# Order of the weight transfers in a projection: adaLN chunks 9 to 11 ahead of the u slab

**Trace summary.** How to read it: one execution, slowest core, us unless ns; L and a number is a source line. 1 busy time by engine, 2 the same in 40 slices (tenths; PEclk the granted TensorE clock), 3 DMA queues, 4 the chain that set the end, 5 groups by cost and what they waited for, 6 DMA issues and landing times.

```text
span 967.6 us, 11960 instructions
## 1 busy us (share of the span) xinstructions
PE 789.9 (82%) x4890; PEld 467.8 (48%) x4890; DVE 278.7 (29%) x693; ACT 153.2 (16%) x324; POOL 166.9 (17%) x258
## 2 busy tenths in 40 slices
PE   2499999999689679676689994499999999999900
PEld 2295688888355355555434554343443444344300
DVE  3633223200012222575313635411111111111028
ACT  1321000000022233313221210000101010000123
POOL 1324100000593000165600000100000000000053
PEclk9878999999655979788899975599999999999955
DMA  9950376700920621709152239667698999999552
GB/s 324 380 181 29 137 223 236 266 4 2 378 107 12 254 83 37 300 3 377 30 162 88 94 126 341 251 238 270 236 397 306 402 401 395 402 399 395 215 196 92
DMA packets 83134, 212.17 MB, mean 219 GB/s; under 512 B 3516, under 2 KB 9948, under 8 KB 80997
## 3 DMA queue, kind: packets, MB, share of 16 engines
q1 hardware_dynamic: 70118, 181.46, 50.9%
q0 software_dynamic: 5472, 19.16, 5.7%
q10 hardware_dynamic: 7488, 10.77, 3.0%
HBM read 197.18 MB, written 17.86 MB: 222 GB/s over the span
## 4 chain that ended last, share of the span: by engine, by line
PE 74%; DVE 8%; DMA 6%; POOL 5%; issue 3%; SPq 3%; ACT 2%; ACTq 0%; POOLq 0%; DVEq 0%
PE ps L2285 17%; PE ps L2288 11%; PE ps L1941 6%; PE ps L1933 6%; PE ps L2195 5%; PE ps L1813 5%; DMA toeplitz<-g_d 3%; PE ps L1902 3%; PE ps L1974 3%; PE ps L1972 3%; PE ps L1992 2%; PE ps L1826 2%; SPq L531 2%; DMA ring<-in_w_out 1%; PE ps L2035 1%
## 5 line engine op out<-in xcount | busy, mean ns | idle before, releaser
L2285 PE MATMUL ps<-ering,xgT 128*128 128x512 f32 x256 | 115.1, 605 | 2.5 <-ACT xgT L801 1.7
L2285 PEld LDWEIGHTS ps<-ering,xgT 128*128 128x128 f32 x256 | 48.6, 194 | 63.4 <-issue 60.1
L2288 PE MATMUL ps<-ering,xgT 128*64 128x512 f32 x320 | 70.7, 595 | 1.2 <-ACT xgT L801 1.2
L1941 PE MATMUL ps<-hT,ring 128*32 128x136 f32 x1024 | 63.1, 424 | 0.0
L1933 PE MATMUL ps<-hT,ring 128*128 128x272 f32 x256 | 59.2, 393 | 0.0
L1941 PEld LDWEIGHTS ps<-hT,ring 128*32 128x32 f32 x1024 | 52.1, 128 | 10.5
L2285 PE MATMUL ps<-ering,aT 128*128 128x512 f32 x128 | 56.2, 593 | 0.0
L768 POOL DMA_INDIRECT xg<-h_d,gidx x13 | 12.3, 949 | 242.8 <-PE ps L1813 210.0
L1933 PEld LDWEIGHTS ps<-hT,ring 128*128 128x128 f32 x256 | 48.5, 190 | 10.3 <-issue 0.4
L1974 PE MATMUL ps<-toeplitz,const 128*128 128x128 f32 (+3 forms) x64 | 32.5, 598 | 25.2 <-DMA toeplitz<-g_d 25.2
L1826 PE MATMUL ps<-ring,silu_c 128*32 128x128 f32 x768 | 27.8, 310 | 24.7 <-DMA ring<-in_ada_w 24.7
(11 more groups left out here) (436 smaller groups left out, 1161.0 us busy)
## 6 DMA issues: line engine op xcount, KB each, us to landing
ering<-in_w_gate SPq DMA_DIRECT2D x16, 2048.0 KB, 17.4
ering<-in_w_up SPq DMA_DIRECT2D x16, 2048.0 KB, 17.4
ering<-in_w_down SPq DMA_DIRECT2D x16, 2048.0 KB, 20.8
ring<-in_ada_w SPq DMA_DIRECT2D x12, 2048.0 KB, 13.1
ring<-in_cache_k SPq DMA_DIRECT2D x8, 1792.0 KB, 10.5
ring<-in_cache_v SPq DMA_DIRECT2D x8, 1792.0 KB, 11.5
ring<-in_w_in SPq DMA_DIRECT2D x4, 2048.0 KB, 22.3
y_d<-ysb ACTq DMA_DIRECT2D x26, 256.0 KB, 6.1
```

The source lines that it names most:

```text
L1941: ins = mm(out[32 * j:32 * j + 32, N4 * i:N4 * (i + 1)], r[:, c0:c0 + 32], hT[:, k, j::TDEC], start=k == 0, stop=k == KD - 1, tile_positio ...
L2285: return mm(out, lhsT=lhs, rhs=ering[slots[0]][:, cols], start=k == 0, stop=k == n - 1)
L2288: ins = mm(out[c, :], lhsT=lhs[:, c], rhs=ering[slot][:, cols], start=k == 0, stop=k == n - 1, tile_position=(0, HT_ * half))
```

**Starting point.**

| what | value |
|---|---|
| time, median of 3 (lowest to highest) | 966.4 us (965.74 to 970.36) |
| the profiled execution: its own time / its span | 969.46 us / 967.6 us |
| TensorE (PE) busy | 789.9 us, 82% of the span |
| DMA mean over the span | 219 GB/s |
| chain that ended last: PE / DVE / DMA | 74% / 8% / 6% |
| of the chain, u slab (L1941) / q and k slabs (L1933) | 6% / 6% |
| of the chain, Toeplitz rows by DMA | 3% |

**Task.**

```python
mod = jnp.einsum('nd,de->ne', jax.nn.silu(c), ada_w) + ada_b   # ada_w: 1024 x 6144
sh1, sc1, g1, sh2, sc2, g2 = [m[:, None, :] for m in jnp.split(mod, 6, axis=-1)]
h = rmsnorm(x, norm1_g) * (1 + sc1) + sh1
z = jnp.einsum('ntd,de->nte', h, w_in)                         # w_in: 1024 x 2048, columns q | k | v | u
...
att = ...    # attention on q, k, v, with cached keys and values for the sample tokens
ssm_y, hT_re, hT_im = s5_branch(u, ...)
...
x = x + g1 * jnp.einsum('nte,ed->ntd', mixed, w_out)
h2 = rmsnorm(x, norm2_g) * (1 + sc2) + sh2
x = x + g2 * hier_moe(h2, ...)
```

**Patch.** The ring's order is changed so that the adaLN chunks 7 to 11 all come right behind the k slab and the u slab is the last item of the projection. TensorE multiplies the chunks 9 to 11 after the k slab and ahead of the u slab, and ScalarE copies them out at the same place. Nothing else differs.

```diff
 RING_ORDER = ([("ada", c) for c in range(N_EARLY)]
               + [("win", V_), ("ada", 4), ("win", Q_), ("ada", 5), ("ada", 6), ("win", K_)]
-              + [("ada", 7), ("ada", 8), ("win", U_)] + [("ada", c) for c in range(9, N_ADA)])
+              + [("ada", c) for c in range(7, N_ADA)] + [("win", U_)])
...
-        late = {3: (5, 6), 7: (7, 8), 11: tuple(range(9, N_ADA))}
+        late = {3: (5, 6), 7: tuple(range(7, N_ADA))}
...
-        for kind, late in ((Q_, (5, 6)), (K_, (7, 8)), (U_, range(9, N_ADA))):
+        for kind, late in ((Q_, (5, 6)), (K_, range(7, N_ADA)), (U_, ())):
```

**After the run.** Slower: a run takes 0.83% more time than it did.

The changed kernel takes 975.18 us (median of 5, 974.47 to 976.68), the kernel before beside it 967.06 us (965.74 to 970.36). The ratio is 1.0083, with a 95% interval of 1.0061 to 1.0104: slower by 8.1 us (5.9 to 10.1). In the 29 executions beside the changed kernel and its variants the kernel before took 957.43 to 971.88 us, always less than any of the five of the changed kernel. Ratios count only executions in the faster state (within 1.5% of the fastest of their kernel) and medians all; two of the profiles, of the kernel before with two transfers cut and with matmuls added, are of slower ones. The profiled execution took 975.17 us, with a span of 973.3 us.

A forecast was written before the change was run, and what follows sets the result against it. TensorE was taken to set the time where the change acts. u's delay of 14.6 us, less 5.3 (tail) and 6 (Toeplitz wait), plus 4 (clock), gave about 7 us slower: 973 us, between 962 and 983.

The forecast's parts named there:

- u's delay: Between the k slab's and u slab's products: TensorE waits, u starts near 193 us instead of 178.24, 14.6 us later.
- The 5.3 us from the tail: Ahead of the decode bias product: the last three adaLN chunks, 5.33 us, leave the tail after the u product.
- The clock's 4 us on the u product: In the u product: the wait for its slab probably lowers the granted clock, lengthening u by about 4 us.
- The 6 us from the Toeplitz wait: Before the score stage: fewer megabytes ahead of the Toeplitz rows, wait 7 to 8 us instead of 13.84, about 6 saved.
- The way to the other side: Score stage, 270 to 307 us: full clock returns up to 18 us, kernel about 955; faster by over 0.5%: chance 0.13.
- The sum: Whole kernel: 14.6 - 5.3 - 6 + 4, about 7 us slower, 973 us.

**Why the prediction was nearly right.**

Predicted were 973 us, 7 us slower, for this reason: the u slab loses its early place in the ring, TensorE waits for it, and only part of the loss comes back at the end of the projection. 975.18 us were measured, 8.1 us slower (ratio 1.0083, 1.0061 to 1.0104).

**The main cause.** The u product starts 21.43 us after the k slab's product instead of 3.63, because its slab is now the third of the 2 MB transfers that may leave only when the k slab's product and the two chunks behind it give their slots back. That is 17.8 us lost. 5.3 us come back because the adaLN chunks 9 to 11 no longer stand between the u product and the decode bias product, and 2.5 us because the wait for the Toeplitz rows is shorter: 14.27 us from the end of the bias product to the first rows before, 11.74 after. What is left, 10.3 us with 0.4 us of slower products, arrives at the score stage, and the stage from there to the end of attention took 126.9 us before and 127.65 after. Where the u slab was moved, the shift followed it: with u as the first of the three transfers it started at 9.76 us and the Toeplitz rows came 3.3 us later than before (two chunks still stand behind u there, 3.5 us); with u third but two transfers ahead of it cut to an eighth, 14.74 us and 3.5 us. The same cut in the kernel before left u at 3.63 us.

**u's delay was predicted at 14.6 us; it was 17.8.** The step that failed is the arrival of the slab, read from the fall of the DMA traffic in the kernel before (about 192.6 us), which puts u 18.2 us after the k product. Two things were left out. The first is the tail of the transfer. In the kernel before, the third 2 MB transfer behind the k slab, sent for at 178.3 us, landed 16.4 us later (DMA view of the kernel before, 178.2 to 179 us):

```profile
ring<-in_ada_w SPq DMA_DIRECT2D x1, 2048.0 KB, 16.4
```

That is at 194.7 us, 20.1 us after the k product, where nobody waited for it. In the changed kernel with the bias table and the key blocks held back until the slab had landed, the traffic fell at about 191 us, a share of 0.14, about two of the 16 DMA engines, went on to 192.0, and u started at 192.57, 20.2 us after the k product. The Trainium skill, "DMA: Bandwidth & Descriptors" (Anatomy of one DMA), gives, for transfers that GpSimd sends, a fixed part of about 2.0 us each, most of it the confirmation after the last byte. For these transfers, sent by the sync engine, the trace shows about 0.5 us between the end of the traffic and the start of u. The second is sharing: the bias table and the key blocks, set free early by the same change, shared the DMA engines with the slab; with them held back u started 1.25 us earlier. With the 1.9 us of the tail this is 3.1 of the 3.2 us.

**The 5.3 us from the tail** were right: the bias product starts 5.2 us less late than u does.

**The clock's 4 us on the u product were wrong.** The prediction let the wait lower the clock and so lengthen u. The clock did fall in the waits, to 0.50 (1.2 GHz), and was still there for the first 4.6 us of u. But the product runs at the same pace at either level: 40 matmuls counted in 2 us at 0.50, and 40 in 2 us at 1.00 in the kernel before; 62.94 us in all against 62.79, where half the pace over 4.6 us would have added about 2.3 us. The adaLN chunks beside it do follow the clock, 3.56 us for 64 matmuls against 1.82, that is 56 and 28 ns each; u's 1024 matmuls take 61 ns each, longer than the chunks at the low clock, so something other than the clock seems to hold them. The error was to carry the price of a low clock from the score tiles over to a product of another form.

**The 6 us from the Toeplitz wait were 2.5.** The prediction let the bias table and two key blocks leave that stretch and put the wait at 7 to 8 us; by the chain of waits it was 11.31 us, 13.84 before. From the end of the u product to the rows the traffic fell as forecast, from 10.72 to 7.08 MB, as the summary lines of the DMA view for 241 to 270 us before and 255 to 277 us after say:

```profile
DMA packets 2274, 10.72 MB, mean 370 GB/s; under 512 B 234, under 2 KB 618, under 8 KB 1727
```

```profile
DMA packets 1904, 7.08 MB, mean 322 GB/s; under 512 B 176, under 2 KB 176, under 8 KB 1648
...
out_kT<-qkT ACTq DMA_DIRECT2D x1, 1088.0 KB, 10.7
out_v<-vrow ACTq DMA_DIRECT2D x1, 1024.0 KB, 12.8
```

But the Toeplitz rows are sent for only after the last key block, which waits for the bias product to free its slot, and in the kernel before part of the traffic had already passed while the adaLN chunks and the bias product ran. In the wait itself (256.09 to 269.93 us before, 264.89 to 276.19 after) it fell only from 5.38 to 4.20 MB:

```profile
DMA packets 1600, 5.38 MB, mean 389 GB/s; under 512 B 175, under 2 KB 319, under 8 KB 1414
```

```profile
DMA packets 1278, 4.20 MB, mean 372 GB/s; under 512 B 156, under 2 KB 156, under 8 KB 1150
...
q10 hardware_dynamic: 623, 1.19, 29.3%
```

The last line is the queue of the stores of k and v (2.2 MB in all), which the prediction left out: they start with the end of the u product. Its 1.19 MB at 372 GB/s would be 3.2 us, an estimate that comes near the 3.5 us missing; no run took the stores away, so this part is not shown.

**The way to the other side** was a score stage at full clock, worth up to 18 us. Part of it came: the first score stretch took 39.8 us instead of 52.6. It was given back after the next wait, where 39.8 us ran at 0.50. In eight profiles of variants of this kernel the stretch from the first Toeplitz rows to the end of attention took 118 to 132 us without following the change, so its swings belong, as far as these show, to the scatter of the total and not to the change.

**The sum was near by luck.** Adding up the terms, two errors (3.2 us too little on u, 3.5 us too much on the Toeplitz wait) made the forecast too low and one (4 us on the clock) too high; that is why the sum of 7 us lies near the 10.3 us of the stage and the 8.1 us of the total. The mechanism of the main term, u's wait for its slab and the part given back behind it, was right. What stays open is the 2 us between the stage and the total. The stage is known from this pair of profiles and from the pair with matmuls added to both kernels, where the rows came 11.9 us later; the bias product alone took 6.9 to 9.6 us in the eight profiles, at mean granted clocks of 0.92 to 0.66. The totals of the variants (ratios 1.0059 to 1.0075, with intervals 0.011 to 0.015 wide) are too wide to rank them; the ranking rests on the stage times of their profiles.

**What to carry to other kernels.**

In a ring, a transfer's place decides behind which product it hides: put the long product's own weights where a slot is free a whole product earlier, and let the transfers nobody waits for hide behind it. Read a slab's arrival from the landing of the transfer that has its place now, not from when the DMA traffic falls, and count the stores and the newly freed loads that will share the engines. When a stage's clock swings by more than the effect sought, compare stage times from a common mark in the traces before trusting totals.

**What was not expected of the hardware.**

- The u product (128x32 weights, 136 columns, four column blocks) keeps its pace of 40 matmuls counted in 2 us at a granted clock of 0.50 and of 1.00, and took 62.7 to 63.1 us in all eight profiles. Its moving operand is read with a stride of four elements; whether that is the reason was not tried.
- The granted clock stayed at 0.50 for 37 us of the score stage in which TensorE was busy without a gap (270 to 307 us of the kernel before), and in the changed kernel with matmuls added it fell from 1.00 to 0.50 within such a stretch (276 to 288 us), with a wait of 2.05 us just ahead of it. The Trainium skill, "TensorE: Matmul & The Clock Gate" (HAM oscillation), puts the fall down to waits for DMA between groups of matmuls; the falls in the waits here agree with that: after a wait of 3.81 us for its transfer, chunk 10 ran at half pace, 3.56 us instead of 1.82. What brought the clock down within the busy stretch, or kept it down for 37 us, no run shows.
